# The state-space cosine made in one engine's pass, and the products of the maxima packed into three blocks with their row one block sooner

## What was changed

The cosine is made on ScalarE alone: the absolute value of the folded turn, and the sine of a quarter turn less that value. ScalarE waits for its own absolute value in between, and VectorE's `turn_waves` goes; its wait for the waves moves to the first use of the cosine, one phase later. The six window products of the next head move from four blocks (2, 1, 2, 1) to three (2, 2, 2). The row product moves from block 4 to block 3, and VectorE's copy of the row from block 5 to block 4; in the order of bank uses the row comes ahead of the turn of the previous head's output.

```diff
-    WIN_AT = {0: (0, 1), 1: (2,), 2: (3, 4), 3: (5,)}
+    WIN_AT = {0: (0, 1), 1: (2, 3), 2: (4, 5)}
...
-            s_uses += [("window", i + 1, n) for n in range(len(WINDOWS))]
+            s_uses += [("window", i + 1, n) for n in range(len(WINDOWS))] + [("row", i + 1, 0)]
         if i:
             s_uses.append(("turn", i - 1, 0))
-        if i + 1 < NH:
-            s_uses.append(("row", i + 1, 0))
...
+                cs.do(pool.memset(quarter[:, :], math.pi / 2))
...
-                    if b == PB - 2 and i + 1 < NH:
+                    if b == LAG + 1 and i + 1 < NH:
                         row(i + 1)
...
-                    nc.scalar.activation(cos_t[:, :, :], arg[:, :, :], ACT.Sin, scale=3.1415925).then_inc(waves_ready, 1)
+                    nc.scalar.activation(cos_t[:, :, :], arg[:, :, :], ACT.Abs).then_inc(folded, 1)
+                    act.wait_ge(folded, i + 1)
+                    act.wait_ge(consts, SS_SET)
+                    nc.scalar.activation(cos_t[:, :, :], cos_t[:, :, :], ACT.Sin, scale=-6.283185, bias=quarter[:, 0:1]).then_inc(waves_ready, 1)
...
                     dve.wait_ge(driven, GB * i + g + 1)
+                    dve.wait_ge(waves_ready, 2 * i + 2)
...
-                def turn_waves(i):
-
-                    dve.wait_ge(waves_ready, 2 * i + 2)
-                    st.then(tt(cos_t[:, :, :], cos_t[:, :, :], cos_t[:, :, :], ALU.mult))
-                    st.then(ts(cos_t[:, :, :], cos_t[:, :, :], -2.0, 1.0, ALU.mult, ALU.add))
...
-                    for ph, work in ((0, whole_turns), (6, turn_waves), (6, add_skip), *((7 + g, lambda i, g=g: scan(i, g)) for g in range(GB))):
+                    for ph, work in ((0, whole_turns), (6, add_skip), *((7 + g, lambda i, g=g: scan(i, g)) for g in range(GB))):
...
-                    if b == PB - 1 and i + 1 < NH:
+                    if b == LAG + 2 and i + 1 < NH:
                         row(i + 1)
```

More of the change, by code:

```diff
@@ L1225, in attend @@
         inv = m.sb("inv", [P, OT, 1])
+        quarter = m.sb("quarter", [P, 1])
         ident, y_tok, gel = keep["ident"], keep["y_tok"], keep["zT"]
@@ L1268, in attend @@
         h_turned, h_ready, k_done, k_copied, k_ready, k_stored, shifted = m.sems("h_turned", "h_ready", "k_done", "k_copied", "k_ready", "k_stored", "shifted")
-        turns_ready, whole_ready, angles, waves_ready, driven, drive_used, x_ready = m.sems("turns_ready", "whole_ready", "angles", "waves_ready", "driven", "drive_used", "x_ready")
+        turns_ready, whole_ready, angles, folded, waves_ready, driven, drive_used, x_ready = m.sems(
+            "turns_ready", "whole_ready", "angles", "folded", "waves_ready", "driven", "drive_used", "x_ready")
         ss_done, ss_copied, ss_turned, gel_copied, own = m.sems("ss_done", "ss_copied", "ss_turned", "gel_copied", "own")
         u_loaded, skip_in = keep["at_u_loaded"], keep["at_skip_in"]
-        MASKS_SET = 6 + 4
+        MASKS_SET = 7 + 4
         SS_SET = MASKS_SET + 2
```

## The computation

```python
# attention, per head: rows of scores less their maximum, exp, weighted values
p = jax.nn.softmax(jnp.where(allowed, q @ k.T * scale + bias, -jnp.inf)); y = p @ v
# state space: 32 groups, 64 complex states each
a_re = mag * jnp.cos(li * dt);  a_im = mag * jnp.sin(li * dt)
_, _, x_re, x_im = lax.associative_scan(_ssm_combine, (a_re, a_im, bu_re, bu_im), axis=1)
y = einsum(x_re, c_re) - einsum(x_im, c_im) + d_skip * u
```

## The kernel as it stood

| | before |
|---|---|
| median of the runs | 1006.31 us |
| the profiled execution | 1002.27 us |
| its span on the slowest core (core 1) | 1000.2 us |
| spans of the 8 cores | 981.8 to 1000.2 us |
| TensorE busy | 873.5 us (87%) |
| VectorE busy | 525.3 us (53%) |
| ScalarE busy | 417.9 us (42%) |
| GpSimd busy | 276.4 us (28%) |

### One profiled run, no edit

How to read it: one execution, slowest core, us unless ns; L and a number is a source line. 1 busy time by engine, 2 the same in 40 slices (tenths; PEclk the granted TensorE clock), 3 DMA queues, 4 the chain that set the end, 5 groups by cost and what they waited for, 6 DMA issues and landing times. The chain is left out here.

```text
span 1000.2 us, 12600 instructions; the slowest of 8 cores (981.8 to 1000.2 us)
## 1 busy us (share of the span) xinstructions
PE 873.5 (87%) x4506; PEld 716.7 (72%) x4506; DVE 525.3 (53%) x1192; ACT 417.9 (42%) x707; POOL 276.4 (28%) x274
## 2 busy tenths in 40 slices
PE   5779988579999999999999379889888889897888
PEld 4557866458888888888888248778677677686666
DVE  3779752653343333334334432856756856842693
ACT  3665743644343333433334233344343453452550
POOL 1301661401000000110000235474475474430000
PEclk9889989579999999999999756899899999899899
DMA  7848685652425153342422491424344454313941
GB/s 208 279 142 207 184 259 195 180 169 76 127 86 152 72 159 95 118 127 76 139 94 75 133 235 46 92 56 110 80 97 109 97 111 98 70 21 124 362 167 43
DMA packets 64582, 131.76 MB, mean 132 GB/s; under 512 B 5848, under 2 KB 36312, under 8 KB 61032
## 3 DMA queue, kind: packets, MB, share of 16 engines
q1 hardware_dynamic: 60568, 117.41, 41.5%
q0 software_dynamic: 3952, 13.55, 4.5%
HBM read 96.14 MB, written 34.80 MB: 131 GB/s over the span
## 5 line engine op out<-in xcount | busy, mean ns | idle before, releaser
L826 POOL TENSOR_TENSOR ke_x_rest<-key_xT,ke_x_lead 128x1024 fp32r<-128x1024 f32 x16 | 38.7, 2418 | 296.6 <-ACT ke_x_lead L927 296.6
L1605 ACT ACTIVATE at_probs<-at_st 128x512 f32<-128x512 f32 (+1 forms) x96 | 49.9, 526 | 166.0 <-PE at_st L1474 99.0
L1474 PE MATMUL at_st<-at_q,at_k 67*128 67x64 f32 (+7 forms) x512 | 105.6, 343 | 8.7 <-DVEq L1714 8.5
L1700 DVE TENSOR_REDUCE at_chunk_max<-at_s 128x1 f32<-128x512 f32 x96 | 64.9, 689 | 83.8 <-PE at_s L1444 53.1
L1491 PE MATMUL at_o<-at_probs,at_v 128*66 128x64 f32 (+3 forms) x512 | 97.0, 328 | 2.4 <-issue 2.4
L113 PE MATMUL ow_blk<-ow_w_rest,ow_x_lead 128*128 128x512 f32 (+1 forms) x176 | 73.3, 417 | 29.1 <-DVE ow_w_rest L511 29.1
L1474 PEld LDWEIGHTS at_st<-at_q,at_k 67*128 67x128 f32 (+1 forms) x512 | 84.4, 209 | 16.7 <-DVEq L1714 10.9
L511 DVE SCALAR_TENSOR_TENSOR ow_w_rest<-ow_w_raw,gain,ow_w_lead 128x512 fp32r<-128x512 f32 (+1 forms) x88 | 62.4, 771 | 39.4 <-ACT ow_w_lead L424 39.1
L1491 PEld LDWEIGHTS at_o<-at_probs,at_v 128*66 128x66 f32 x512 | 63.8, 154 | 18.9 <-issue 9.4
L1035 DVE TENSOR_SCALAR ke_stat<-ke_stat 128x1 f32<-128x1 f32 x16 | 2.4, 152 | 140.8 <-ACT ke_x_tok L932 140.8
L424 ACT ACTIVATE ow_w_lead<-ow_w_raw,gain 128x512 fp32r<-128x512 f32 (+1 forms) x88 | 55.7, 694 | 39.8 <-DMA ow_w_raw<-in_w_own 29.0
(11 more groups left out here) (377 smaller groups left out, 2123.2 us busy)
## 6 DMA issues: line engine op xcount, KB each, us to landing
ow_w_raw<-in_w_own SPq DMA_DIRECT2D x40, 512.0 KB, 7.3
me_w_raw<-in_w_mix SPq DMA_DIRECT2D x10, 1024.0 KB
key_xT<-in_xT SPq DMA_DIRECT2D x16, 512.0 KB, 5.1
ke_x_tok<-in_x SPq DMA_DIRECT2D x16, 512.0 KB
key_w<-in_w_key SPq DMA_DIRECT2D x24, 256.0 KB, 4.1
scratch_fv<-ke_fv_out SPq DMA_DIRECT2D x16, 264.0 KB, 3.2
scratch_mv<-ke_mv_out SPq DMA_DIRECT2D x16, 264.0 KB, 2.2
at_v<-scratch_fv SPq DMA_DIRECT2D x4, 1056.0 KB, 9.4
```

Of the source, the lines that this page charges most:

```text
L826: pool.tensor_tensor(x_rest[:, t % 2, :, :], xT[:, t % 2, :, :], x_lead[:, t % 2, :, :].bitcast(F32), ALU.subtract).then_inc(x_split, 1)
L1474: ins = nc.tensor.matmul(out, k[0:f, ks].bitcast(F32), q[0:f, qs].bitcast(F32), start=True, stop=not diagonal)
L1605: nc.scalar.activation(probs[:, n % RING, 0:cols], st_ps[n % ST][:, 0:cols], ACT.Exp).then_inc(probs_ready, 1)
L1700: v.tensor_reduce(chunk_max[r, i % 2, t, w:w + 1], s_ps[use % 2][r, :], AX.X, ALU.max).then_inc(s_out, 1)
```

## On the chip

Run time went down by 1.1%.

The median fell from 1004.74 us to 995.84 us (993.99 to 999.28, four runs of each): a ratio of 0.9893, 95% interval 0.9850 to 0.9937. In a second comparison, twelve runs beside twenty-three of the kernel before, the ratio was 0.9931 (0.9890 to 0.9972). The two intervals overlap; the change brings between 0.3 and 1.5%. The ratios, and the means over cores further down, leave out the executions in which one die ran at a lower granted clock and the time was longer; the medians take in all. The profiled execution took 993.99 us, its slowest core 992.1 us, the eight cores 979.4 to 992.1 us.

A forecast was written before the change was run, and what follows sets the result against it. TensorE was taken to set the attention stage's pace (busy 287 of 320 us), so only its 22.7 us of waits counted. Row 8, banks 5 and drive 3 us won, less 5 us new: net about 11 us, 995 us, range 986 to 1003.

The forecast's parts named there:

- The main cause: Attention rounds: VectorE waits 2.31 us for ScalarE's second sine, then squares 1.23 and 2.28 us, delaying all behind; 3.5 us removed.
- The row's wait: TensorE's 8.5 us of waits for the copied row of maxima nearly all go (8 us), also through the sooner copy.
- The new wait ahead of the row product: Sixth window ends only a block ahead, so TensorE may wait for last maxima: 0.3 us in 15 heads, 5 us.
- The strongest way to the other side: Longer waves delay exponentials; row product waits over 1 us every head, 15 us and more against 16 gained; about 1008 us.
- The banks and the drive: TensorE's waits for score banks (8.4 us) lose some 5 us, those for the drive (5.8 us) lose 3 us.
- ScalarE's longer waves: ScalarE gets one more pass of about 1.04 us and a short wait for itself; it has the room.
- Net about 11 us, the same on every core: Whole kernel: TensorE's waits won less the new row-product wait give about 11 us, equal on all cores.

## Looking back

### Why the time came out as predicted, and where the sum behind it was wrong

The time forecast was 995 us; 995.84 us was measured, and in a second comparison 999.81 us beside 1006.11 us. The direction held, and the size in the first comparison; over both comparisons the mean time fell by 0.7% (1004.7 to 997.4 us) where 1.1% was forecast. The sum behind it, 16 us of TensorE's waits won less 5 us of a new one, did not hold in full, and that the first median came within 1 us is in part luck, as the end of this section shows.

**The main cause held.** It is the cosine: with the cosine moved to ScalarE alone and windows and row left where they were, the kernel took 997.58 us against 1006.89 us (0.9924), which is all or most of the 0.9893 and 0.9931 of the whole change. Within it, what counts is that the squaring followed ScalarE's last wave. Before, on core 1, VectorE waited 2.31 us for it, then worked 1.23 and 2.28 us, and only then could anything go on. With the squaring gone and the wait kept at its old place the kernel took 0.9940 of before, and the mean of the eight core spans was 7.4 us shorter. With two such passes put into the whole change, but ahead of the last wave, it took 0.9947, within 0.002 of the whole change; there they took 1.9 us a round in place of 3.3 us. The squaring where it stood, in the chain wave, square, first product with the cosine, was the cost, and the forecast named it. How much of that is its place, and how much that it met GpSimd's work there (below), no kernel told apart.

**The row's wait: right.** The step said that TensorE's 8 us for the copied row nearly all go; over the eight cores they went from 7.8 to 0.6 us. The sooner copy alone does it: with windows and row moved and the cosine left on VectorE this wait was gone from the stage on all eight cores, while the cosine alone left 4.2 us. The forecast had named the cosine first and the copy as a help.

**The new wait ahead of the row product: right in size, wrong in kind.** Forecast were 5 us as 0.3 us in each of 15 heads. 5.0 us were measured on the mean of the cores, as two waits of 2.5 us on core 4. They come where a round's slow products stand in VectorE's list ahead of the last maxima: ahead of the wait that ends at 629.57 us an add, a scan and the last products took 0.82, 1.43 and 1.17 us beside GpSimd's work, where add and scan took 0.43 and 0.69 us one block later. With windows and row moved alone the wait was 0.5 us. The strongest way to the other side that was forecast, over 1 us of it in every head and 1008 us, did not come; its own terms, 15 us against 16 us, make about 1005 us.

**The banks and the drive: half right.** 5 us of the bank waits were to go, with the cosine behind them; 2.6 us went (7.5 to 4.9 us), and only with both parts: 7.3 us stayed with the cosine alone, 8.7 us with windows and row alone. 3 us of the drive's were to go; the one for bank b went whole (5.8 us), the one for bank a, which the forecast didn't count, stayed (7.3 and 7.2 us).

**ScalarE's longer waves: not in the sum.** The forecast held that ScalarE had the room. But its copy of the previous head's output stands behind the waves, and TensorE waited for it before the next head's first weighted product: 4.5 us in place of 2.4 us, and 4.7 us with the cosine alone. On core 4 the copy (L1612) ended at 732.43 us and the product (L1492) began at 732.53 us, in the timeline of each:

```profile
732.07 0.36 ACT L1612 ACTIVATE at_y<-at_o 66x256 f32<-66x256 f32 x1
```

```profile
732.53 1.05 PE L1492 MATMUL at_o<-at_probs,at_v 128*66 128x256 f32 x4 [2.84 <-issue]
```

**The failed step: "Net about 11 us, the same on every core".** TensorE's idle time in the attention stage (first to last weighted product) fell by 8.2 us (31.4 to 23.2 us, mean of the eight cores): the waits for row, banks and drive gave the 16 us of the forecast (7.2, 2.6 and 5.9 us), and the two new costs took 7.1 us (5.0 and 2.1 us) in place of 5 us. Its busy time rose by 3.2 us (277.3 to 280.5 us), so that the stage got 4.9 us shorter (308.6 to 303.7 us), and the mean of the core spans over the runs compared 4.4 us (991.5 to 987.1 us). What ate the rest is the granted clock. In the stage it fell from 0.936 to 0.920, and TensorE was at 1.2 GHz for 35.6 us in place of 32.1 us between 620 and 890 us. Over the whole span the mean granted clock fell from 0.918 (45 runs) to 0.909 (12 runs, standard error 0.002). The sum took the clock as given.

That loss comes only with both parts together: the mean granted clock was 0.918 with the cosine alone and 0.917 with windows and row moved alone. With the cosine alone TensorE idled 27.3 us, 4 us more than with the whole change, but spent only 26.1 us at half clock, and the mean core span was 985.1 us, 2.0 us shorter (error of the difference 1.1 us). So on top of the cosine the packing and the sooner row won 4 us of waiting and gave it back. Here is one place of it, on core 4 of the whole change: a line is a stretch of 3 us (from, to, length), then the busy us of TensorE with the number of products, of its weight load, VectorE, ScalarE and GpSimd, and the granted clock.

```profile
660.00:663.00 3.00, 2.71 (x17) 2.04 (x17) 2.90 (x5) 0.39 (x2) 2.92 (x3) 1.00 0.02 8
663.00:666.00 3.00, 1.39 (x6) 0.72 (x6) 2.96 (x7) 1.52 (x3) 0.86 (x1) 0.88 0.62 158
666.00:669.00 3.00, 3.00 (x11) 2.15 (x10) 2.83 (x8) 0.00 (x0) 0.00 (x0) 0.50 0.69 203
669.00:672.00 3.00, 2.40 (x11) 1.81 (x10) 2.86 (x8) 1.09 (x2) 0.00 (x0) 0.50 0.00 0
672.00:675.00 3.00, 3.00 (x15) 2.36 (x14) 1.43 (x4) 0.00 (x0) 2.37 (x2) 0.50 0.00 0
675.00:678.00 3.00, 3.00 (x16) 2.49 (x16) 0.00 (x0) 0.60 (x1) 2.92 (x3) 0.50 0.00 0
678.00:681.00 3.00, 3.00 (x22) 2.58 (x21) 0.00 (x0) 0.00 (x0) 2.78 (x3) 0.85 0.00 0
```

And the same core of the kernel before, around a row's wait of 2.74 us, the largest but one that the whole change removed there:

```profile
654.00:657.00 3.00, 1.39 (x8) 0.86 (x6) 2.93 (x3) 1.16 (x3) 3.00 (x2) 1.00 0.00 0
657.00:660.00 3.00, 1.88 (x5) 1.51 (x5) 2.79 (x5) 0.00 (x0) 2.76 (x3) 0.68 0.47 55
660.00:663.00 3.00, 3.00 (x9) 1.84 (x8) 2.93 (x5) 0.60 (x1) 2.91 (x3) 0.50 0.28 38
663.00:666.00 3.00, 3.00 (x15) 2.76 (x14) 2.83 (x7) 0.09 (x1) 0.82 (x1) 0.69 0.92 257
666.00:669.00 3.00, 3.00 (x22) 2.43 (x21) 2.90 (x9) 1.62 (x4) 0.00 (x0) 1.00 0.20 34
```

In both, the clock falls to half (1.2 GHz) just behind a stretch in which TensorE waited. In the whole change that wait is 1.57 us, up to 664.66 us; the clock stays at half from 665 to about 678 us, and one further wait lies in that time (0.60 us, up to 669.84 us). In the kernel before it is back after some 7 us. At half clock TensorE makes 11 to 16 products (of several shapes) in the 3 us in which it makes 22 just after. An estimate from these counts: the 53 products of the 12 us from 666 us would take about 7 us at the rate of 22 in 3 us, so the fall in the whole change cost some 5 us, three times the wait ahead of it. That the clock is lower with both parts together is measured, in twelve runs; that the place of the remaining waits is the reason is read from these timelines and wasn't tested by moving them.

The Trainium skill, page "TensorE: Matmul & The Clock Gate", section "What's actually happening", has it that the default is the halved clock and that activity lifts it. The falls behind waits agree with that, 0.50 and 1.00 being the levels in the rows above. The runs also show that less idle time in all does not bring the clock up by itself: from the cosine alone to the whole change idle fell by 4 us while the mean granted clock fell from 0.918 to 0.909 (half clock 26.1 to 35.6 us in one execution of each).

**The kernel's time fell by more than its cores.** The time is that of the slowest of eight cores. It stood 11.2 us above their mean before (45 runs) and 8.5 us after (12 runs, standard error 0.9 us), and only 7.3 us in the four runs of the first comparison. This is the luck in the 995.84 us: the cores' mean was 987.1 us in both comparisons, 4.4 us less than before. The mean of the times of the same runs fell by 7.3 us (1004.7 to 997.4 us): 4.4 us of it are the cores' mean, and 2.7 us how far the slowest one stands above it. Whether the change has a part in that is open: with the cosine alone the gap was 10.1 us. A slower core in either profile begins the stage at a low clock: 0.66 from 592 to 632 us on core 1 before, 0.65 on core 2 after.

### What to carry to other kernels

Work on an engine with room costs what stands behind it in a dependent chain: 3.3 us a round behind the last wave cost 6 to 7 us of the mean core span, 1.9 us a round in the wave's shadow 1.3 us, about its error. So ask first where the work can start and what runs beside it there, then how long it is. Where TensorE sets the pace, sum the granted clock beside the waits: a change that takes waits away can leave the rest where they halve the clock, and give its gain back. And with eight cores whose slowest counts, compare the mean of the core spans too; it settles parts of half a per cent that the kernel's time leaves open.

### What the hardware showed that was not expected

**The squaring took so long because it met GpSimd.** The scale-and-add pass over 128x1028 took 2.28 us in seven rounds of the kernel before and 0.70 us in the eighth, where no product of GpSimd's follows the wave (mean 2.084 us). In the timeline of core 4 it runs beside GpSimd's product of angles, which takes 2.94 us there and 1.90 us after the change:

```profile
653.02 1.23 DVE L1763 TENSOR_TENSOR at_waves<-at_waves 128x1028 f32<-128x1028 f32 x1 [2.31 <-ACT at_waves L1638]
654.29 2.28 DVE L1764 TENSOR_SCALAR at_waves<-at_waves 128x1028 f32<-128x1028 f32 x1
```

```profile
653.08 2.94 POOL L1381 TENSOR_TENSOR at_arg<-at_par,at_step_no 128x1028 f32<-128x1028 f32 x1 [4.22 <-ACT at_waves L1638]
```

The eighth round, core 1:

```profile
893.36 0.70 DVE L1764 TENSOR_SCALAR at_waves<-at_waves 128x1028 f32<-128x1028 f32 x1
```

The times read as if the two took turns: the first pass of VectorE starts 0.06 us ahead of GpSimd's product and keeps its 1.23 us, the product takes 1.04 us more than alone, and the second pass, begun at 654.29 us, ends 0.55 us behind the product's end at 656.02 us.

**The meeting didn't go away, it moved.** GpSimd's products are still released by the last wave, and now meet the scans and products of the round. Groups of the stage after, with count, busy us and mean ns; before they stood at 27.5, 14.1 and 16.8 us.

```profile
L1750 DVE TENSOR_TENSOR_SCAN at_z<-at_par,at_drive 128x256 f32<-128x256 f32 x32 | 32.5, 1017 | 1.1
L1755 DVE TENSOR_TENSOR at_xc<-at_z,at_waves 128x32 f32<-128x32 f32 x64 | 20.3, 357 | 1.1
...
L1747 DVE TENSOR_TENSOR at_drive<-at_drive 128x256 f32<-128x256 f32 x32 | 19.8, 619 | 1.0
```

So of the 26.5 us that the squaring took (16.7 and 9.8 us), 14.2 us came back in these three, in part on the same chain, and ahead of the last maxima for which the row product now waits. The products that read PSUM did not stretch: 0.42 us before and after, beside GpSimd too. The Trainium skill, page "SBUF — State Buffer", section "SBUF: two separate sides", says that VectorE and GpSimd share one pair of ports as an exclusive lock, which a VectorE operation with two SBUF inputs, or in a mode that uses two ports, needs. The trace agrees: the scan, the add and the last products have two SBUF inputs and stretched (scan 0.69 to 1.43 us, add 0.43 to 1.37 us), the products from PSUM have one and kept their time. The scale-and-add pass has one SBUF input and waited too; which mode it ran in the trace does not tell.

**The absolute value loads no table.** ScalarE's row for it shows 8 passes of 1.04 us and no load of its own. The Trainium skill, page "ScalarE: Activation LUTs", section "Table sets: the hidden batching unit", says that cheap functions such as the absolute value are in every set; the trace agrees.
